# A head's division planned one round later, behind other heads' maxima, in a two-block transformer kernel

## The chip, the cores and the metric

The kernel runs on one core of one Trainium2 chip. The metric is the device time of one execution in microseconds; lower is better. The names of the engines in the rows are PE (TensorE matrix products), PEld (its weight loads), DVE (VectorE), ACT (ScalarE), POOL (GpSimd) and SP (SyncE, which issues the transfers).

## The reference

In short, `reference(...)` runs two transformer blocks, one after the other, on one sequence of 256 tokens of width 1024, in float32. The first block has two layers. Each is a mixer with three kinds of heads (six causal softmax heads called moba, four difference heads, six stick-breaking heads) and then cross attention of four heads to a memory of 256 rows:

```
q0..: p = softmax(q @ k.T * scale + mask);          o = p @ v          # moba, cross
diff: p = softmax(q1 @ k1.T) - lam * softmax(q2 @ k2.T);  o = p @ v    # difference heads
stick: z = q @ k.T * scale; log_beta = -softplus(-z); log_rest = log_beta - z
       o = exp(log_beta + sums of later log_rest, masked) @ v          # stick-breaking
```

The second block works on 272 tokens (16 meta tokens in front): feed-forward, an even mixer (eight softmax heads over keys picked by an index score and a top-k, and eight retention heads), feed-forward twice, an odd mixer (eight windowed softmax heads with a sink, and average pooling over 2, 4, 8 and 16 rows), feed-forward.

## The kernel before

**Tiles and products.** Activations stay on the chip, transposed (features on partitions). Weights stream in as tiles of 128 columns. ScalarE rounds a tile to `w_hi` (L1284), VectorE makes the rest `w_lo` (L1393), and TensorE runs 24 products for each tile (L1178 to L1180): hi by hi, hi by lo, lo by hi, for eight chunks of 128 rows. VectorE evicts the result, mostly with a scaling by the norm (L1404).

**The plan.** A Python planner writes one list of steps. Every engine walks this list and runs its own part of each step, in the order of the list; between engines there are semaphores only. So where a step stands in the list fixes its place in the queue of each engine that has a part in it. Buffers are rings (eight PSUM banks, five `probs`, six `stats` rows, three `stick` buffers), and a ring entry is handed on with the marks after which it is free.

**Rounds.** `weave` plans a mixer in rounds. In each round every running unit (a head and a block of 128 query rows, with usually three running) goes forward to its next `yield`, and then the filler plans one weight tile, whose products are meant to lie beside the units' work. When the tiles are used up the rounds go on without them; this is called the drain.

**A softmax head** is `attend`. Its steps are `scores`, `weigh`, `turn` and `mix`:
- `scores`: product (PE L1221); row maximum (DVE L1464 without a mask, L1467 with one); its negative times the scale, called the shift (DVE L1384; with a sink L1385 comes ahead of it); exponentials and their sum (ACT L1333).
- `weigh`, the division: VectorE waits for the exponentials, adds the sink's (L1480), takes the reciprocal (L1482) and multiplies the row by it (L1384, `prob<-prob,stat`).
- `turn`, two rounds later: transposes (PE L1231), copied by ScalarE (`prob_t`, L1284).
- `mix`: product with the values (PE L1237), copied by ScalarE.

In the kernel before, `weigh` is planned in the same round as `scores`, so VectorE's division stands directly behind the same head's maximum and shift:

```
            w = add("weigh", p=p, stat=st_, nq=nq, nk=nk, sink=sink, exp=st.exp, inv=sig("inverse"), done=sig("weighed"))
            ...
            stats.free[si] = [w.done]
            yield True
            yield True
            for m in turn_and_mix(p, w.done, nq, kblocks, values, v_marks, place, write):
```

**A difference head** has two maxima, one shift, two exponentials (ACT L1339), and the division with its two shares (DVE L1495 and the three instructions after it), all in one step `diff`. **A stick head** has in one step `stick` ScalarE's magnitude, exponential and logarithm, VectorE's lower part (L1385), its two logs (L1507, L1388), and GpSimd's mask (L1576). Two rounds later comes `stick_between`.

Other lines in the rows: L1568 and L1570 are GpSimd's two instructions that rotate queries and keys (the second adds `turn_qk`, which VectorE makes at L1416); L1534 is the retention heads' product with a decay table; L1524 and L1526 are the passes of the top-k search; L1547 and L1388 `od_pooled` are the running sums of pooling, and L1278 the product with their result.

Of the kernel before, what the change touches and what calls it, by code (L numbers as in the profile page):

```python
# [217 lines left out]
def program(nc, ins, out, where, ewhere):  # L218
    ctx = ExitStack()
    with ctx:  # L220
# [293 lines left out]
        def attend(q, k, qk_marks, nq, nk, kblocks, bias, bias_marks, scale, values, v_marks, place, write, sink=None):  # L514
            while not (probs.open() and psum.open() and stats.open()):
                yield True
            b, o, free = psum.take()
            pi, p, pfree = probs.take()
            si, st_, sfree = stats.take()
            st = add("scores", q=q, k=k, nq=nq, nk=nk, o=o, p=p, stat=st_, bias=bias, sink=sink, scale=scale,  # L520
                     ready=flat(qk_marks), free=flat(free), pfree=flat(pfree), sfree=flat(sfree), bias_ready=flat(bias_marks),
                     scored=sig("scored"), top=sig("row_max"), shift=sig("shift"), exp=sig("exp"))
            psum.free[b] = [st.exp if bias is None else st.top]
            w = add("weigh", p=p, stat=st_, nq=nq, nk=nk, sink=sink, exp=st.exp, inv=sig("inverse"), done=sig("weighed"))
            if sink is not None:
                st["sink_max"], w["sink_total"] = sig("sink_max"), sig("sink_total")
            stats.free[si] = [w.done]
            yield True
            yield True
            for m in turn_and_mix(p, w.done, nq, kblocks, values, v_marks, place, write):  # L530
                probs.free[pi] = [m] if m else None
                yield True
# [112 lines left out]
        with ExitStack() as s1:  # L645
# [97 lines left out]
            for l in range(DEPTH):  # L743
# [12 lines left out]
                def diff_unit(hd, qb, l=l, mixed_marks=mixed_marks, r_dqk=r_dqk, r_dv=r_dv):  # L756
                    nk = P * (qb + 1)
                    t = hd // 2
                    while not (probs.open() and psum.open() and stats.open()):
# [9 lines left out]
                             top=[sig("row_max") for _ in range(2)], shift=sig("shift"),  # L769
                             exp=[sig("exp") for _ in range(2)], inv=sig("inverse"), lam_ready=lam_ready,  # L770
                             share=[sig("share") for _ in range(2)], done=sig("weighed"))
                    psum.free[b] = [st.top[1]]
                    stats.free[si] = [st.done]
                    yield True
                    yield True
# [15 lines left out]
                def stick_unit(hd, r_sqk=r_sqk, r_sv=r_sv, mixed_marks=mixed_marks):  # L791
# [9 lines left out]
                    psum.free[b] = [a.rest]  # L801
                    yield True
                    yield True
                    b2, o2, free2 = psum.take()
# [574 lines left out]
        def vector(eng):  # L1379
# [10 lines left out]
            for st in steps:  # L1390
# [94 lines left out]
                elif st.kind == "diff":  # L1485
# [6 lines left out]
                    w.wait_ge(st.top[1])  # L1492
                    scaled(stat[:, 2:4], stat[:, 0:2], -st.scale, ALU.mult).then_inc(S["shift"], 1)
                    w.wait_ge(st.exp[1])
                    eng.reciprocal(stat[:, 6:8], stat[:, 4:6]).then_inc(S["inverse"], 1)  # L1495
# [6 lines left out]
                elif st.kind == "stick":  # L1502
                    soft, log_beta, log_rest, z = st.st[:, 0, :], st.st[:, 1, :], st.st[:, 2, :], st.o[:, 0:384]
                    w.wait_ge(st.mag, *st.sfree)
                    scaled(log_beta, z, st.scale, ALU.mult, 0.0, ALU.min).then_inc(S["stick_low"], 1)
                    w.wait_ge(st.soft, st.low)
                    eng.tensor_tensor(log_beta, log_beta, soft, ALU.subtract).then_inc(S["stick_beta"], 1)  # L1507
# [49 lines left out]
        def gpsimd(eng):  # L1557
            w = Engine(eng, S)
            for st in steps:
# [11 lines left out]
                elif st.kind == "gate":  # L1571
                    w.wait_ge(st.e3)
                    eng.tensor_tensor(st.dst, st.dst, st.g, ALU.mult).then_inc(S["gated"], 1)
                elif st.kind == "stick":
                    w.wait_ge(st.rest, SETUP)
# [130 lines left out]
```

## Time and profile before

| | before |
|---|---|
| median of 3 runs | 1780.41 us (1779.86 to 1780.43) |
| profiled execution | 1780.15 us, its span 1778.4 us |
| mean granted clock of TensorE | 0.946 of 2.4 GHz |
| PE busy | 1655.7 us (93%) |
| DVE busy | 1022.5 us (57%) |
| ACT busy | 864.6 us (49%) |
| POOL busy | 415.7 us (23%) |

The busy times are sums over the span of one execution. A timeline row gives start, duration, engine, source line, operation, the output and inputs by the program's names, and in brackets how long the engine had been idle before it and what ended that. Several equal instructions in a row are put together, with their number behind x. The granted clock is given as a share of full speed: 1.00 is 2.4 GHz and 0.50 is 1.2 GHz.

### The profile page before, as it was taken

Reading aid. Unit: us, or ns where it says so; the run is one execution under the profiler, and the core shown is the slowest. Engines: PE = TensorE matmul, PEld = TensorE weight load, DVE = VectorE, ACT = ScalarE, POOL = GpSimd, SP = SyncE. Lnnn points to the kernel's source line nnn. Section 1 sums busy time; section 2 is a strip of 40 time slices with the busy share of each in tenths; the row PEclk is TensorE's granted clock in tenths of the full one; section 3 lists DMA queues with packets and bytes.
Section 4 is the critical chain, followed back from the end, with each engine's and each line's share of the span. In section 5 each row is a group of like instructions: output and inputs, shape, how many; then the busy total and the mean of one; then the engine's idle time right before and its main releaser. Section 6 shows DMA issues by size and latency. Waiting matters only on the chain. (4 is left out here: it accounts for less than half of the span.)

```text
span 1778.4 us, 30472 instructions
## 1 busy us (share of the span) xinstructions
PE 1655.7 (93%) x11933; PEld 1527.5 (86%) x11933; DVE 1022.5 (57%) x1933; ACT 864.6 (49%) x1688; POOL 415.7 (23%) x411
## 2 busy tenths in 40 slices
PE   3999879899896999999799999999999998899999
PEld 3888678888685999998678799999999997599999
DVE  4666655666665555546844455555565555556653
ACT  4455754455755444434364555444444445454442
POOL 4024251424244121111111242211211110132210
PEclk8899888999898999999799999999999999689999
DMA  5443242443232555643223245556555553135554
GB/s 180 125 135 102 91 131 86 146 135 102 90 95 95 173 171 165 188 157 100 72 94 110 88 137 178 169 174 172 175 178 178 167 183 114 36 127 183 186 182 141
DMA packets 73950, 245.02 MB, mean 138 GB/s; under 512 B 9168, under 2 KB 12496, under 8 KB 73808
## 3 DMA queue, kind: packets, MB, share of 16 engines
q1 hardware_dynamic: 73808, 243.08, 42.7%
q8 instruction: 95, 1.56, 0.4%
q14 instruction: 47, 0.39, 0.1%
HBM read 242.00 MB, written 1.05 MB: 137 GB/s over the span
## 5 line engine op out<-in xcount | busy, mean ns | idle before, releaser
L1178 PE MATMUL bank<-xa_hi,w_hi 128*128 128x272 f32 (+1 forms) x2136 | 632.4, 296 | 13.1 <-POOL xa_lo L1562 12.0
L1180 PE MATMUL bank<-xa_hi,w_lo 128*128 128x272 f32 (+1 forms) x2136 | 620.6, 291 | 0.0
L1179 PE MATMUL bank<-xa_lo,w_hi 128*128 128x272 f32 (+1 forms) x2136 | 618.8, 290 | 0.0
L1393 DVE TENSOR_TENSOR w_lo<-w_raw,w_hi 128x1024 fp32r<-128x1024 f32 (+2 forms) x472 | 571.4, 1213 | 67.1 <-ACT w_hi L1284 66.2
L1284 ACT ACTIVATE w_hi<-w_raw 128x1024 fp32r<-128x1024 f32 (+2 forms) x472 | 472.2, 1003 | 137.1 <-PE bank L1180 113.8
L1178 PEld LDWEIGHTS bank<-xa_hi,w_hi 128*128 128x128 f32 x2136 | 411.2, 192 | 31.6 <-issue 22.0
L1179 PEld LDWEIGHTS bank<-xa_lo,w_hi 128*128 128x128 f32 x2136 | 411.7, 193 | 0.7
L1180 PEld LDWEIGHTS bank<-xa_hi,w_lo 128*128 128x128 f32 x2136 | 411.2, 193 | 0.0
L1178 PE MATMUL bank<-ffn_hi,w_hi 128*128 128x272 f32 (+1 forms) x704 | 201.7, 287 | 0.0
L1179 PE MATMUL bank<-ffn_lo,w_hi 128*128 128x272 f32 (+1 forms) x704 | 201.3, 286 | 0.0
L1180 PE MATMUL bank<-ffn_hi,w_lo 128*128 128x272 f32 (+1 forms) x704 | 200.9, 285 | 0.0
L1562 POOL TENSOR_TENSOR ffn_lo<-whole,ffn_hi 128x272 fp32r<-128x272 f32 (+1 forms) x84 | 102.8, 1224 | 401.1 <-ACT ffn_hi L1284 401.1
L1178 PE MATMUL bank<-xb_hi,w_hi 128*128 128x256 f32 (+1 forms) x448 | 136.5, 305 | 18.1 <-DVE w_lo L1393 12.8
L1179 PEld LDWEIGHTS bank<-ffn_lo,w_hi 128*128 128x128 f32 x704 | 132.6, 188 | 0.0
L1180 PEld LDWEIGHTS bank<-ffn_hi,w_lo 128*128 128x128 f32 x704 | 132.4, 188 | 0.0
L1178 PEld LDWEIGHTS bank<-ffn_hi,w_hi 128*128 128x128 f32 x704 | 132.3, 188 | 0.0
L1179 PE MATMUL bank<-xb_lo,w_hi 128*128 128x256 f32 (+1 forms) x448 | 130.8, 292 | 0.0
L1180 PE MATMUL bank<-xb_hi,w_lo 128*128 128x256 f32 (+1 forms) x448 | 130.7, 292 | 0.0
L1284 ACT ACTIVATE ffn_hi<-whole 128x272 fp32r<-128x272 f32 (+1 forms) x88 | 37.7, 428 | 176.9 <-DVE whole L1515 176.9
L1388 DVE SCALAR_TENSOR_TENSOR h<-bank,h 128x256 f32<-128x256 f32 (+1 forms) x80 | 34.5, 431 | 141.6 <-PE bank L1180 141.5
L1562 POOL TENSOR_TENSOR xa_lo<-whole,xa_hi 128x272 fp32r<-128x272 f32 (+1 forms) x62 | 61.0, 993 | 217.3 <-ACT xa_hi L1284 217.3
L1178 PEld LDWEIGHTS bank<-xb_hi,w_hi 128*128 128x128 f32 x448 | 89.3, 199 | 24.8 <-DVE w_lo L1393 13.4
(252 smaller groups left out, 2203.5 us busy)
## 6 DMA issues: line engine op xcount, KB each, us to landing
w_raw<-in_ffn_in SPq DMA_DIRECT2D x176, 512.0 KB, 3.4
w_raw<-in_ffn_out SPq DMA_DIRECT2D x64, 512.0 KB, 3.6
w_raw<-in_w_in SPq DMA_DIRECT2D x48, 512.0 KB, 3.3
w_raw<-in_ev_in SPq DMA_DIRECT2D x41, 512.0 KB, 3.3
w_raw<-in_ffn_out SPq DMA_DIRECT2D x32, 384.0 KB, 4.0
w_raw<-in_w_out SPq DMA_DIRECT2D x16, 512.0 KB, 3.3
w_raw<-in_od_in SPq DMA_DIRECT2D x10, 512.0 KB, 3.4
w_raw<-in_w_xk SPq DMA_DIRECT2D x8, 512.0 KB, 4.8
```

The costliest lines, as they stand in the source:

```text
L1178: eng.matmul(o, w_h, a_h, start=first, stop=False)
L1179: eng.matmul(o, w_h, a_l, start=False, stop=False)
L1180: return eng.matmul(o, w_l, a_h, start=False, stop=last)
L1284: return eng.activation(o, i, ACT.Copy)
L1388: return eng.scalar_tensor_tensor(out=o, in0=a, scalar=s, in1=b, op0=op0, op1=op1)
L1393: eng.tensor_tensor(st.dst, st.src, st.hi.bitcast(F32), ALU.subtract).then_inc(S["lo"], 1)
L1562: eng.tensor_tensor(st.lo, st.y, st.hi.bitcast(F32), ALU.subtract).then_inc(S["split_g"], 1)
```

## The change

The division leaves the round of its scores and is planned in the next round, in all three kinds of heads. In `attend` the `yield` goes ahead of `weigh`. In the difference head the division becomes a step of its own, `diff_weigh`, and in the stick head the two logs (with GpSimd's mask) become `stick_logs`. The rounds in which the transposes, `stick_between` and the products with the values are planned are the same as before. A stats row, and the bank of a stick head, are given back by an instruction that comes one round later.

```diff
@@ attend
             psum.free[b] = [st.exp if bias is None else st.top]
+            if sink is not None:
+                st["sink_max"] = sig("sink_max")
+            yield True
             w = add("weigh", p=p, stat=st_, nq=nq, nk=nk, sink=sink, exp=st.exp, inv=sig("inverse"), done=sig("weighed"))
             if sink is not None:
-                st["sink_max"], w["sink_total"] = sig("sink_max"), sig("sink_total")
+                w["sink_total"] = sig("sink_total")
             stats.free[si] = [w.done]
-            yield True
             yield True
@@ diff_unit
-                             exp=[sig("exp") for _ in range(2)], inv=sig("inverse"), lam_ready=lam_ready,
-                             share=[sig("share") for _ in range(2)], done=sig("weighed"))
+                             exp=[sig("exp") for _ in range(2)])
                     psum.free[b] = [st.top[1]]
+                    yield True
+                    st = add("diff_weigh", nk=nk, p=p, stat=st_, exp=st.exp, lam=st.lam, inv=sig("inverse"),
+                             lam_ready=lam_ready, share=[sig("share") for _ in range(2)], done=sig("weighed"))
                     stats.free[si] = [st.done]
-                    yield True
                     yield True
@@ stick_unit
                     psum.free[b] = [a.rest]
                     yield True
+                    add("stick_logs", o=o, st=st_, scale=a.scale, soft=a.soft, low=a.low, beta=a.beta, rest=a.rest,
+                        masked=a.masked)
                     yield True
@@ vector
                     scaled(stat[:, 2:4], stat[:, 0:2], -st.scale, ALU.mult).then_inc(S["shift"], 1)
+                elif st.kind == "diff_weigh":
+                    nk, stat = st.nk, st.stat
                     w.wait_ge(st.exp[1])
...
                     scaled(log_beta, z, st.scale, ALU.mult, 0.0, ALU.min).then_inc(S["stick_low"], 1)
+                elif st.kind == "stick_logs":
+                    soft, log_beta, log_rest, z = st.st[:, 0, :], st.st[:, 1, :], st.st[:, 2, :], st.o[:, 0:384]
                     w.wait_ge(st.soft, st.low)
@@ gpsimd
-                elif st.kind == "stick":
+                elif st.kind == "stick_logs":
                     w.wait_ge(st.rest, SETUP)
```

No instruction is added or removed, and the orders of TensorE, ScalarE and SyncE are the same in both kernels. In the changed kernel the line numbers are higher by 5 in VectorE's helpers and in `weigh` (L1384 is L1389, L1393 is L1398, L1404 is L1409, L1482 is L1487), and by 9 further down.

This is VectorE's queue at the end of cross attention (the last four of the eight units; moba_k is the name of the buffer that the last query tile goes to). Before:

```order
L1404 TENSOR_TENSOR moba_k<-bank,rstd 128x256
L1393 TENSOR_TENSOR w_lo<-w_raw,w_hi 128x512
L1464 TENSOR_REDUCE stat<-bank 128x1
L1384 TENSOR_SCALAR stat<-stat 128x1
L1482 RECIPROCAL stat<-stat 128x1
L1384 TENSOR_SCALAR prob<-prob,stat 128x256
L1464 TENSOR_REDUCE stat<-bank 128x1
L1384 TENSOR_SCALAR stat<-stat 128x1
L1482 RECIPROCAL stat<-stat 128x1
L1384 TENSOR_SCALAR prob<-prob,stat 128x256
```

The same place in the changed kernel:

```order
L1398 TENSOR_TENSOR w_lo<-w_raw,w_hi 128x512
L1487 RECIPROCAL stat<-stat 128x1
L1389 TENSOR_SCALAR prob<-prob,stat 128x256
L1487 RECIPROCAL stat<-stat 128x1
L1389 TENSOR_SCALAR prob<-prob,stat 128x256
L1469 TENSOR_REDUCE stat<-bank 128x1
L1389 TENSOR_SCALAR stat<-stat 128x1
L1469 TENSOR_REDUCE stat<-bank 128x1
L1389 TENSOR_SCALAR stat<-stat 128x1
L1487 RECIPROCAL stat<-stat 128x1
L1389 TENSOR_SCALAR prob<-prob,stat 128x256
L1487 RECIPROCAL stat<-stat 128x1
```

The divisions of the pair of units before have moved behind the tile's lower half, and the last two maxima now stand together, ahead of both of their divisions.

VectorE's queue in the odd mixer, at the last round that has a weight tile, from the shift of a head with 144 keys. Before:

```order
L1384 TENSOR_SCALAR stat<-stat 128x1
L1480 TENSOR_TENSOR stat<-stat 128x1
L1482 RECIPROCAL stat<-stat 128x1
L1384 TENSOR_SCALAR prob<-prob,stat 128x144
L1384 TENSOR_SCALAR whole<-bank,cols 128x256
L1404 TENSOR_TENSOR od_raw<-bank,rstd 128x272
L1547 TENSOR_TENSOR od_run<-od_raw 128x271
L1547 TENSOR_TENSOR od_run<-od_run 128x269
L1547 TENSOR_TENSOR od_run<-od_run 128x265
L1547 TENSOR_TENSOR od_run<-od_run 128x257
L1388 SCALAR_TENSOR_TENSOR od_pooled<-od_run,od_raw 128x256
L1393 TENSOR_TENSOR w_lo<-w_raw,w_hi 128x1024
```

In the changed kernel:

```order
L1389 TENSOR_SCALAR stat<-stat 128x1
L1389 TENSOR_SCALAR whole<-bank,cols 128x256
L1409 TENSOR_TENSOR od_raw<-bank,rstd 128x272
L1556 TENSOR_TENSOR od_run<-od_raw 128x271
L1556 TENSOR_TENSOR od_run<-od_run 128x269
L1556 TENSOR_TENSOR od_run<-od_run 128x265
L1556 TENSOR_TENSOR od_run<-od_run 128x257
L1393 SCALAR_TENSOR_TENSOR od_pooled<-od_run,od_raw 128x256
L1398 TENSOR_TENSOR w_lo<-w_raw,w_hi 128x1024
L1485 TENSOR_TENSOR stat<-stat 128x1
L1487 RECIPROCAL stat<-stat 128x1
L1389 TENSOR_SCALAR prob<-prob,stat 128x144
```

The three instructions of the division have gone from ahead of the pooling's sums to behind the next tile's lower half.

GpSimd's queue in the first mixer, where the tiles of the moba heads are rotated beside the first stick heads. Before:

```order
L1570 TENSOR_TENSOR moba_k<-moba_k,turn_qk 128x256
L1576 TENSOR_TENSOR stick<-stick,consts 128x384
L1568 TENSOR_TENSOR moba_q<-raw_qk,rope_cos 128x256
L1570 TENSOR_TENSOR moba_q<-moba_q,turn_qk 128x256
L1576 TENSOR_TENSOR stick<-stick,consts 128x384
L1568 TENSOR_TENSOR moba_k<-raw_qk,rope_cos 128x256
L1570 TENSOR_TENSOR moba_k<-moba_k,turn_qk 128x256
```

In the changed kernel:

```order
L1579 TENSOR_TENSOR moba_k<-moba_k,turn_qk 128x256
L1577 TENSOR_TENSOR moba_q<-raw_qk,rope_cos 128x256
L1579 TENSOR_TENSOR moba_q<-moba_q,turn_qk 128x256
L1585 TENSOR_TENSOR stick<-stick,consts 128x384
L1577 TENSOR_TENSOR moba_k<-raw_qk,rope_cos 128x256
L1579 TENSOR_TENSOR moba_k<-moba_k,turn_qk 128x256
```

The first stick head's mask stands one rotation later, and the second one's, which stood ahead of the last rotation of a key, now stands behind it.

## Rows read from the trace of the kernel before

**Rows 1.** The page: busy times, and the chain that ended last

```profile
PE 1655.7 (93%) x11933; PEld 1527.5 (86%) x11933; DVE 1022.5 (57%) x1933; ACT 864.6 (49%) x1688; POOL 415.7 (23%) x411
...
PE 39%; DVE 2%; ACT 1%; issue 1%; POOL 0%; ACTq 0%; DVEq 0%
```

**Rows 2.** VectorE by line: busy us, mean ns | idle before, releaser

```profile
L1482 DVE RECIPROCAL stat<-stat 128x1 f32<-128x1 f32 (+1 forms) x80 | 13.0, 163 | 48.8 <-ACT prob L1333 48.2
...
L1495 DVE RECIPROCAL stat<-stat 128x2 f32<-128x2 f32 x16 | 2.7, 166 | 16.9 <-ACT prob L1339 16.9
...
L1480 DVE TENSOR_TENSOR stat<-stat 128x1 f32<-128x1 f32 x16 | 2.5, 159 | 13.0 <-ACT prob L1333 13.0
```

**Rows 3.** TensorE's waits: us in total, times, longest us

```profile
PE bank L1221 <- POOL moba_k L1570: 6.5, 4, 2.1
...
PE bank L1278 <- DVE od_pooled L1388: 3.9, 1, 3.9
```

**Rows 4.** Timeline of cross attention in layer 1, PE and DVE

```profile
524.81 0.92 PE L1221 MATMUL bank<-cross_k,moba_q 128*128 128x256 f32 x3 [0.93 <-DVE moba_q L1404]
...
539.32 0.44 PE L1231 MATMUL bank<-consts,prob 128*128 128x128 f32 x2 [0.45 <-DVE prob L1384]
541.02 0.44 PE L1231 MATMUL bank<-consts,prob 128*128 128x128 f32 x2 [1.27 <-DVE prob L1384]
...
538.71 0.16 DVE L1482 RECIPROCAL stat<-stat 128x1 f32<-128x1 f32 x1 [0.63 <-ACT prob L1333]
...
540.41 0.16 DVE L1482 RECIPROCAL stat<-stat 128x1 f32<-128x1 f32 x1 [0.63 <-ACT prob L1333]
```

**Rows 5.** Window of filled rounds: length, busy of PE, PEld, DVE, ACT, POOL; then PEclk

```profile
900.00:920.00 20.00, 20.00 (x141) 16.02 (x140) 8.84 (x25) 12.55 (x40) 3.83 (x5) 1.00 0.27 91
```

**Rows 6.** Timeline beside the first stick heads, POOL, DVE and PE

```profile
112.30 1.00 POOL L1576 TENSOR_TENSOR stick<-stick,consts 128x384 f32<-128x384 f32 x1 [1.64 <-DVE stick L1388]
...
114.13 1.52 POOL L1570 TENSOR_TENSOR moba_k<-moba_k,turn_qk 128x256 f32<-128x256 f32 x1
...
112.90 0.42 DVE L1416 TENSOR_TENSOR turn_qk<-bank,rope_sin 128x256 f32<-128x256 f32 x1 [0.68 <-PE bank L1213]
...
115.75 0.46 PE L1221 MATMUL bank<-moba_k,moba_q 64*128 64x128 f32 x2 [1.23 <-POOL moba_k L1570]
```

**Rows 7.** Timeline of the even mixer's first division, DVE and PE

```profile
877.35 0.16 DVE L1482 RECIPROCAL stat<-stat 128x1 f32<-128x1 f32 x1 [0.58 <-ACT prob L1333]
...
879.65 0.38 PE L1231 MATMUL bank<-consts,prob 128*128 128x128 f32 x2
...
884.97 0.57 PE L1178 MATMUL bank<-xa_hi,w_hi 128*128 128x272 f32 x1 [0.71 <-DVE stat L1467]
```

**Rows 8.** Timeline of the even mixer's drain, DVE and PE

```profile
1012.34 0.59 DVE L1534 TENSOR_TENSOR prob<-bank,ev_decay 128x416 f32<-128x416 f32 x1 [3.24 <-issue]
...
1017.98 0.69 PE L1237 MATMUL bank<-prob_t,ev_av 128*64 128x128 f32 x2 [2.21 <-ACT prob_t L1284]
```

**Rows 9.** Timeline of the odd mixer's last filled rounds, DVE and PE

```profile
1509.82 0.16 DVE L1480 TENSOR_TENSOR stat<-stat 128x1 f32<-128x1 f32 x1 [0.76 <-ACT prob L1333]
...
1515.86 0.16 DVE L1480 TENSOR_TENSOR stat<-stat 128x1 f32<-128x1 f32 x1 [0.87 <-ACT prob L1333]
...
1522.63 0.16 DVE L1480 TENSOR_TENSOR stat<-stat 128x1 f32<-128x1 f32 x1 [0.76 <-ACT prob L1333]
...
1515.32 0.38 PE L1278 MATMUL bank<-od_pooled,od_mix 128*128 128x256 f32 x1
...
1526.85 0.80 PE L1278 MATMUL bank<-od_pooled,od_mix 128*128 128x256 f32 x1 [3.91 <-DVE od_pooled L1388]
```

**Rows 10.** Windows of the odd mixer, columns as in rows 5

```profile
1525.00:1526.00 1.00, 0.00 (x0) 0.00 (x0) 0.93 (x3) 0.00 (x0) 0.11 (x1) 0.97 0.00 0
1526.00:1527.00 1.00, 0.15 (x1) 0.15 (x1) 0.96 (x3) 0.00 (x0) 0.00 (x0) 0.50 0.00 0
...
1527.00:1566.00 39.00, 36.93 (x119) 20.49 (x120) 13.96 (x65) 16.70 (x63) 2.92 (x4) 0.50 0.05 14
```

More of the change, by code:

```diff
@@ L1502, in vector @@
                 elif st.kind == "stick":
-                    soft, log_beta, log_rest, z = st.st[:, 0, :], st.st[:, 1, :], st.st[:, 2, :], st.o[:, 0:384]
+                    log_beta, z = st.st[:, 1, :], st.o[:, 0:384]
                     w.wait_ge(st.mag, *st.sfree)
                     scaled(log_beta, z, st.scale, ALU.mult, 0.0, ALU.min).then_inc(S["stick_low"], 1)
+                elif st.kind == "stick_logs":
+                    soft, log_beta, log_rest, z = st.st[:, 0, :], st.st[:, 1, :], st.st[:, 2, :], st.o[:, 0:384]
                     w.wait_ge(st.soft, st.low)
```

## The prediction

> **What bounds the kernel now.** I began with the page: the busy shares and the chain that ended last. TensorE works 93% of the span, VectorE 57%, and of the shares of the chain 39% lie on TensorE and 2% on VectorE [rows 1]. So a change that moves VectorE's instructions about, and adds or removes none, can only pay where TensorE stands still for something that VectorE makes.
>
> Then VectorE's groups by line, for what the divisions cost that engine. The first instruction of a division waits for the exponentials: 48.8 us over 80 reciprocals (L1482), 13.0 us over 16 sums with a sink (L1480), 16.9 us over 16 reciprocals of the difference heads (L1495), together 78.7 us, 0.6 to 1.1 us at a time [rows 2]. That is what the change aims at. These are waits of VectorE; they count only where TensorE is behind them.
>
> Third, the view of TensorE's waits by cause, for what stands behind them. There are few: 6.5 us for rotated moba keys out of GpSimd in four places, 3.9 us once for the pooled rows of the odd mixer [rows 3], and 0.45 + 1.27 us for the divided probabilities in cross attention of layer 1 [rows 4]. In the rounds that have a weight tile to fill with, nothing is left to gain: from 900 to 920 us, in such rounds, TensorE is busy 20.00 of 20.00 us [rows 5]. An eviction that comes 0.6 us sooner there gives a bank back that nobody waits for. So I walked through the places where TensorE stops, and put the new order of VectorE and GpSimd beside them.
>
> **The change part by part.** Nothing is added or removed on any engine, no transfer moves, and the orders of TensorE, ScalarE and SyncE are the same row for row. The sum is made against the profiled execution, 1780.15 us (span 1778.4); the median of three runs is 1780.41, 0.26 above it.
>
> *Cross attention, layer 1.* The last two heads of this stage have no tile behind them. VectorE finds head seven's maximum, waits 0.63 us for its exponentials (538.71), divides, and only then finds head eight's maximum; the second wait, 0.63 again, is at 540.41 [rows 4]. In the new order both maxima come first, so head eight's goes into the first wait: the maximum and its shift are over at about 538.6, its exponentials end at about 539.4, and its division at about 540.0 where it was 541.0. The first transpose stays (539.32), the second comes 1.0 us sooner and keeps 0.2 to 0.3 of its 1.27 us. Before them, the eviction of a query tile stood behind a division that ran past the tile's end, and TensorE waited 0.93 us for it [rows 4]; without the division ahead it begins 0.35 us sooner, and in the next round TensorE's shorter wait gives some 0.15. **Term: 1.5 us**, between 1.0 (the pieces at the tiles come to nothing) and 2.2 (both transposes stop waiting, 1.72, and the 0.5 besides).
>
> *Stick-breaking beside the moba keys.* In the trace GpSimd applies the second head's mask (112.30, 1.00 us, after a wait of 1.64 for VectorE's logs) ahead of the key's rotation; its last addition begins at 114.13, and the scores wait 1.23 us for it. That addition needs VectorE's turned rows, ready at 112.90 + 0.42 = 113.32 [rows 6]. In the new order the mask stands behind the rotation, so the addition starts at 113.3: 0.8 us sooner. The same pattern is in layer 1. **Term: 2 x 0.8 = 1.6 us**, between 0 (if the mask of the head before, which is still ahead, takes the place of this one) and 2.5 (both waits gone).
>
> *Even mixer.* Here VectorE itself is full, and this is the place that speaks against the change. After the wait at 877.35 come the division, an eviction, a weight tile's lower half, a bias and two passes of the top-k search. The transpose at 879.65 found its probabilities long divided [rows 7]. In the new order that division stands behind all of them. Taking out the two waits of 0.58 us brings the lower half forward by 0.95 (it then waits for ScalarE), and the division ends near 882.0: TensorE gets a **new wait of about 2.3 us** at this transpose. Before, however, it stood still a little later (two waits, the last of them ahead of the tile at 884.97 [rows 7]). Following the transposes, scores and retention products with the durations that they have, I get the tile at 884.7 to 885.1. **Term: 0**, between a gain of 0.7 (the wait at 884.97 goes) and a loss of 1.0.
>
> *Drain of the even mixer.* At 1012.34 VectorE waits until the decay table has landed, 3.24 us. The last long division, which used to be done by then, now stands behind that product and ahead of nothing that it could hide under: one reciprocal and one multiplication, 0.5 us, before the last maximum. TensorE waits 2.21 us at 1017.98 for what comes out of that chain [rows 8]. **Term: a loss of 0.5 us**, between 0 and 0.9.
>
> *Odd mixer.* VectorE runs behind TensorE here: three rounds in a row have the wait for exponentials (0.76, 0.87, 0.76 us), and behind the last one the evictions and the running sums that make the pooled rows, for which TensorE waits 3.91 us [rows 9]. Without them VectorE gains until it meets TensorE: the eviction behind the second wait starts at 1515.86 + 0.67 (the rest of that division) = 1516.53 and needs the product that ends at 1515.32 + 0.38 = 1515.70, so no more than 0.83 is gained up to there; the third wait adds 0.76. The divisions do not leave the stretch (one from the round before comes in for each that goes out), so they give nothing more. Pooled rows come 1.6 us sooner. **Term: 1.6 us**, between 0.8 (the last wait alone) and 2.4 (all three).
>
> *The clock at that place.* In this kernel's rows the granted clock falls from 2.4 to 1.2 GHz while TensorE waits: 0.97 in 1525:1526, 0.50 in 1526:1527, and it stays at 0.50 through the 39 us that follow [rows 10]. If it falls at the same moment, TensorE works from about 1525.25 to 1525.96 at full clock, on what took it twice as long: **0.7 us more**, between 0 and 1.
>
> The Trainium skill, "TensorE: Matmul & The Clock Gate", section "HAM oscillation — how this bites in real kernels", says that a wait between pieces of work lets TensorE's clock drop, so that the next piece starts cold. The rows of the odd mixer agree: the clock fell inside the wait of 3.91 us. By that rule alone a wait made shorter by 1.6 us might not drop the clock at all, and the new wait in the even mixer might drop it there; both are among the rivals below.
>
> *What costs nothing, and under what.* Filled rounds: a division now ends one tile's lower half and one maximum later, but the transpose comes a whole round after that, behind a tile of 24 products. In layer 0 the stage of cross attention ends ahead of a longer wait of TensorE, for GpSimd's sums of squares (the longest of its kind in the kernel). Drains behind the mixers: TensorE or the last maximum sets the pace, and the last head has no other to stand behind. The bank that the stick logs hold, and the statistics rows, are given back a round later, in rings that the plan still finds open, since the orders of TensorE and ScalarE don't change.
>
> **Sum.** -(1.5 + 1.6 + 0 + 1.6 + 0.7) + 0.5 = -4.9 us, so 1780.15 - 4.9 = **1775.2 us**. All ends together would be 1771 (a gain of 2.2 + 2.5 + 0.7 + 2.4 + 1.0) and 1780 (1.0 + 0.8 gained, 1.9 lost); they will not all fall one way, and I give the likeliest case 1773 to 1778.
>
> **The rivals.**
> *Every wait only moves.* ScalarE's exponentials or the next lower half come due where the division was, and the places above give half a microsecond each at most. For it: TensorE's waits that touch a division directly are 1.72 us in 1778, and three of my five gains rest on a neighbour that becomes free. Against: in the odd mixer VectorE has no other wait left in that stretch. About 1779.
>
> *The clock holds, and a small gain becomes a large one.* If it does not fall inside the shortened wait of the odd mixer, the drain's 39 us, with TensorE busy 36.93 us at 0.50 [rows 10], run at 2.4 GHz. At most half of the 36.93 goes, 18; the round trips over VectorE and ScalarE don't shrink, and I take 14: about 1761. If it only falls later, what took 8 us at half clock takes 4 for each 4 us of delay: about 1771. For it: the wait would end near 1525.25, ahead of the moment at which the clock fell (about 1525.95 [rows 10]). Against: that fall follows on idle time before it, and 2.3 us of that remain.
>
> *Slower: transposes wait for late divisions.* This is the mechanism of 879.65 in other rounds. Wherever VectorE is full, the division sits behind an eviction, a lower half and a maximum, some 2 us; where the transpose comes sooner than that, each round pays what is missing. To decide the sign it must take back 4.9 us and 3.6 more: 8.5 us, or 0.5 us in 17 of the 96 heads with a softmax. For it: the even mixer does it once, and if the clock falls in that new wait, what follows it runs at half pace as well. Against: TensorE has work between the division and the transpose in every filled round. About 1784.
>
> **How the numbers follow.** No change and this one can be told apart from about 0.2%, 3.6 us. Chances: my forecast 0.52; every wait only moves 0.21; the clock holds in part 0.13 and through the drain 0.07; slower 0.07. The range is to leave out the clock held through the drain (0.07), the slower case (0.07) and a little of the second: 1768 to 1779.7. Faster by more than 0.2% means under 1776.8: six sevenths of my case and both clock cases, 0.64. Within: the rest of mine and nearly all of "only moves", 0.28. Slower by more than 0.2%: 0.08.
>
> **What the new profile would show.** Right: VectorE's wait at its reciprocals and sums falls from 78.7 us to under 30; the second transpose of cross attention waits 0.3 us at most; the scores beside the stick mask wait 0.4 and not 1.2; the product of the pooled rows starts 1.6 us sooner against the round before, near 1522.7 (1526.85 less these 1.6, and less the 2.6 gained before it); a new wait of about 2.3 us for probabilities in the even mixer; TensorE's busy time the same but for the clock. Wrong: more than one new wait of that kind; a different stretch at 0.50; or less than half of each gain where I put it.

## The result: slower by 0.44%

The changed kernel takes 1788.54 us in the median of 5 runs (1787.02 to 1789.01), the kernel before 1780.43 (1779.86 to 1780.91). The ratio is 1.0044, with a 95% interval of 1.0029 to 1.0058. I had forecast 1775.2 and given "slower" 8 in 100.

The profiled execution took 1788.74 us, its span 1786.9, 8.5 more than before. These are the lines of its page that answer to [rows 1], and the divisions of [rows 2] in VectorE's groups by line:

```profile
PE 1663.7 (93%) x11933; PEld 1534.6 (86%) x11933; DVE 1021.9 (57%) x1933; ACT 862.6 (48%) x1688; POOL 407.0 (23%) x411
...
PE 40%; DVE 1%; ACT 1%; issue 1%; POOL 0%; ACTq 0%
```

```profile
L1487 DVE RECIPROCAL stat<-stat 128x1 f32<-128x1 f32 (+1 forms) x80 | 12.4, 155 | 0.7
...
L1502 DVE RECIPROCAL stat<-stat 128x2 f32<-128x2 f32 x16 | 2.5, 158 | 2.3 <-ACT prob L1344 2.3
L1485 DVE TENSOR_TENSOR stat<-stat 128x1 f32<-128x1 f32 x16 | 2.5, 156 | 7.0 <-ACT prob L1338 7.0
```

The change did what it says: VectorE's wait for exponentials went from 78.7 us to 10.0. And TensorE is busy 8.0 us longer with the same instructions, which is nearly all of the loss. It ran at the lower clock for longer: its mean granted clock is 0.942 where it was 0.946. The view of its waits says where to look:

```profile
PE bank L1242 <- ACT prob_t L1289: 9.9, 11, 2.7
...
PE bank L1252 <- POOL stick L1585: 4.2, 4, 1.7
...
PE bank L1226 <- POOL moba_k L1579: 4.1, 2, 2.1
...
PE bank L1236 <- DVE prob L1389: 3.1, 4, 2.2
PE bank L1283 <- DVE od_pooled L1393: 2.5, 1, 2.5
```

The waits of [rows 3] shrank as worked out (moba keys 6.5 to 4.1, pooled rows 3.9 to 2.5). The second line is new: a stick head's second part (`stick_between`, PE L1252; L1247 before) waits for GpSimd's mask. I then took TensorE's products, whose order is the same in both kernels, and wrote down how much later each begins than before. In us, from the starts in the two timelines:

| product of TensorE | start before | start after | later by |
|---|---|---|---|
| layer 0: stick scores beside the last moba head | 182.52 | 181.28 | -1.24 |
| stick_between | 191.74 | 192.67 | +0.93 |
| product with values after the next tile | 196.67 | 200.69 | +4.02 |
| end of the mixer (sums of squares) | 216.97 | 221.40 | +4.43 |
| cross attention, sums of squares | 251.10 | 256.73 | +5.63 |
| layer 1: scores beside the mask | 382.42 | 386.55 | +4.13 |
| product with values ahead of it | 457.76 | 462.75 | +4.99 |
| stick_between | 458.40 | 465.53 | +7.13 |
| product with values after the next tile | 463.33 | 473.53 | +10.20 |
| end of the mixer (sums of squares) | 483.62 | 494.23 | +10.61 |
| cross attention, sums of squares | 517.76 | 529.66 | +11.90 |
| cross attention, last product with values | 541.55 | 551.76 | +10.21 |
| even mixer, first scores | 869.40 | 879.25 | +9.85 |
| even mixer, last products with values | 1017.98 | 1027.83 | +9.85 |
| odd mixer, pooled rows | 1526.85 | 1535.92 | +9.07 |
| drain of the odd mixer | 1531.72 | 1540.13 | +8.41 |

So two short stretches, one in each layer, lose 5.3 us (-1.24 to +4.02) and 5.2 us (+4.99 to +10.20), together more than the whole loss. The drain of each mixer loses another 0.4, and 1.2 and 1.3 go behind the two drains; the rest of the program wins. Here is the first stretch in the changed kernel, VectorE, then GpSimd, then TensorE:

```profile
188.35 1.23 DVE L1398 TENSOR_TENSOR w_lo<-w_raw,w_hi 128x1024 fp32r<-128x1024 f32 x1 [1.17 <-ACT w_hi L1289]
189.49 0.15 DVE L1487 RECIPROCAL stat<-stat 128x1 f32<-128x1 f32 x1
189.68 0.80 DVE L1389 TENSOR_SCALAR prob<-prob,stat 128x256 f32<-128x256 f32 x1
190.40 0.55 DVE L1516 TENSOR_TENSOR stick<-stick 128x384 f32<-128x384 f32 x1
190.98 0.56 DVE L1393 SCALAR_TENSOR_TENSOR stick<-bank,stick 128x384 f32<-128x384 f32 x1
...
191.62 1.00 POOL L1585 TENSOR_TENSOR stick<-stick,consts 128x384 f32<-128x384 f32 x1 [1.28 <-DVE stick L1393]
...
192.67 0.70 PE L1252 MATMUL bank<-stick,consts 128*128 128x256 f32 x2 [1.70 <-POOL stick L1585]
```

And in the kernel before, the same head's mask, and TensorE without a wait:

```profile
188.22 1.02 POOL L1576 TENSOR_TENSOR stick<-stick,consts 128x384 f32<-128x384 f32 x1 [3.10 <-DVE stick L1388]
...
191.74 0.60 PE L1247 MATMUL bank<-stick,consts 128*128 128x256 f32 x2
```

Before, the mask was done at 189.24, 2.5 us ahead of the product that needs it. In the new order the two logs stand behind a tile's lower half (which itself waits 1.17 us for ScalarE) and behind a moba head's division, and the mask ends at 192.62, as the product begins. Nothing else stands between 190.9 and 192.67 on TensorE. Then the clock goes. Windows of the changed kernel (us, busy of PE, PEld, DVE, ACT, POOL, granted clock, DMA share, GB/s), and the same length of the kernel before:

```profile
192.00:193.00 1.00, 0.33 (x2) 0.30 (x3) 1.00 (x3) 0.88 (x3) 0.62 (x1) 1.00 0.21 82
193.00:194.00 1.00, 1.00 (x6) 0.90 (x4) 0.70 (x1) 0.92 (x4) 0.24 (x1) 0.62 0.00 0
194.00:200.00 6.00, 5.94 (x26) 5.27 (x25) 2.21 (x8) 2.73 (x7) 2.46 (x3) 0.50 0.26 89
200.00:202.00 2.00, 2.00 (x14) 1.65 (x14) 1.21 (x2) 0.72 (x2) 0.00 (x0) 0.98 0.00 0
```

```profile
190.00:196.00 6.00, 5.94 (x44) 5.15 (x44) 5.15 (x12) 4.96 (x11) 2.93 (x3) 1.00 0.26 91
```

TensorE is busy 5.94 of 6 us in both, with 26 products in the one and 44 in the other: it runs at 1.2 GHz from about 193.2 to 200.0. The waits (1.70, and 0.20 at a transpose ahead of it) put the product back by 2.2 us, the clock behind them puts the work back by some 3.1 more, 0.5 at once and 2.6 up to the end of the next tile. The second time, at 465.53, the wait is again 1.70 us, and the loss 2.1 and 3.1.

### The profile page after: what moved, and what is told of

Same layout as the page of the kernel before. It is cut to its first block and busy times, and to the rows that moved or that the text cites. A ratio compares the mean times of both kernels' runs of the same rounds, so it can differ in the third digit from the quotient of the medians.

```text
span 1786.9 us, 30472 instructions
## 1 busy us (share of the span) xinstructions
PE 1663.7 (93%) x11933; PEld 1534.6 (86%) x11933; DVE 1021.9 (57%) x1933; ACT 862.6 (48%) x1688; POOL 407.0 (23%) x411
## 5 line engine op out<-in xcount | busy, mean ns | idle before, releaser
L1398 DVE TENSOR_TENSOR w_lo<-w_raw,w_hi 128x1024 fp32r<-128x1024 f32 (+2 forms) x472 | 571.0, 1213 | 80.2 <-ACT w_hi L1289 79.9
L1393 DVE SCALAR_TENSOR_TENSOR h<-bank,h 128x256 f32<-128x256 f32 (+1 forms) x80 | 34.5, 431 | 144.3 <-PE bank L1185 144.2
```

The source lines that it names most:

```text
L1393: return eng.scalar_tensor_tensor(out=o, in0=a, scalar=s, in1=b, op0=op0, op1=op1)
L1398: eng.tensor_tensor(st.dst, st.src, st.hi.bitcast(F32), ALU.subtract).then_inc(S["lo"], 1)
```

## The experiments

How far an execution can be trusted had to be found first. On the chip of E1 to E4 the kernel before spread from 1776 to 1789 us in 35 executions (median 1780.54), many near 1780 and some near 1786, so I read the medians and the ratios, and from the profiles only waits, and differences that come back in several of them. Theory A is that the late mask makes the loss; theory B, the divisions that stand behind a tile's lower half; theory C, that the clock's falls are drawn anew in each execution.

**E1, only the stick logs late.** All divisions are back in their old round; VectorE's and GpSimd's parts of `stick_logs` stay as in the change (here only the place in the plan):

```diff
@@ stick_unit
                     psum.free[b] = [a.rest]
                     yield True
+                    add("stick_logs", o=o, st=st_, scale=a.scale, soft=a.soft, low=a.low, beta=a.beta, rest=a.rest,
+                        masked=a.masked)
                     yield True
```

> Only the stick heads' logs (and with them GpSimd's mask) go one round later; all divisions stay where they were. Theory A (the loss is the late mask: TensorE's product of stick_between waits for it, and the clock falls there): TensorE waits for the mask again in both layers, by 0.7 to 1.7 us, and the time is above 1782; if the clock falls in both waits, 1788 to 1792. Theory B (the loss comes from the divisions that stand behind a tile's lower half): no wait for the mask above 0.5 us beyond the place near 117, and 1778 to 1780.

Measured: 1778.41 us (12 runs), ratio 0.9974 (0.9960 to 0.9988), faster, and in theory B's range. Waits for the mask: 0.8 us in two places, those of 0.4 beside the scores. The product in question begins with no wait, at full clock:

```profile
190.28 0.60 PE L1249 MATMUL bank<-stick,consts 128*128 128x256 f32 x2
...
192.00:200.00 8.00, 7.94 (x54) 6.61 (x54) 6.88 (x20) 4.62 (x12) 3.77 (x5) 1.00 0.27 89
```

Theory A as I had put it fell: late logs by themselves make no mask that is late by more than 0.4 us. This part of the change is a gain.

**E2, all divisions late, the stick logs early** (the diff of E1 left out of the changed kernel).

> All divisions (softmax and difference heads) one round later, the stick heads' logs as before. Theory A: the two waits of 1.7 us for the mask and the half clock behind them are gone, which gives back 5.6 us in each layer: 1776 to 1779. Theory B: the loss stays, 1786 to 1789.

Measured: 1782.89 us (1781.04 to 1785.77), ratio 1.0004 (0.9990 to 1.0018): no difference that can be told. The median lies between the two expectations and meets neither; by the ratio, the loss is gone without the logs as well. The late divisions are not free in the same place, though. TensorE waits twice there, 1.16 us together, and comes out 1.3 us later in each layer, but at full clock:

```profile
190.49 0.43 PE L1240 MATMUL bank<-prob_t,moba_v 128*64 128x128 f32 x2 [0.67 <-ACT prob_t L1287]
191.41 0.44 PE L1234 MATMUL bank<-consts,prob 128*128 128x128 f32 x2 [0.49 <-DVE prob L1387]
...
192.00:200.00 8.00, 7.88 (x51) 6.21 (x50) 6.46 (x14) 6.56 (x17) 3.52 (x4) 1.00 0.35 122
```

**E3, only the softmax heads' divisions late** (the lines on the sink's marks are left out here).

```diff
@@ attend
+            yield True
             w = add("weigh", p=p, stat=st_, nq=nq, nk=nk, sink=sink, exp=st.exp, inv=sig("inverse"), done=sig("weighed"))
             stats.free[si] = [w.done]
-            yield True
             yield True
```

> Only the divisions of the softmax heads one round later. Theory A: 1776 to 1780, cross attention of layer 1 shorter by 1.5 us, even mixer by some 0.8, both kept. Theory B: 1784 or more.

Measured: 1785.25 us (1780.41 to 1786.29), ratio 1.0013 (0.9999 to 1.0027). The median lies in theory B's range, while the ratio puts the loss at 0.13%, of 0.44% to be explained. Inconclusive on its own: its profile is that of its fastest execution (1780.41), and its longest wait for divided probabilities is 1.4 us. It has the two waits of E2 (0.68 and 0.49 us) and the same 1.3 us lost, again at full clock.

**E4, only the difference heads' divisions late** (`diff_weigh` as in the change, the rest undone).

> Only the divisions of the difference heads one round later. Theory A: 1780 within 1.5 us, except if the clock falls at another point of the two drains; then up to 1.2 us a layer more. Theory B, since these are the longest divisions (4 instructions) in the drains: 1783 or more.

Measured: 1785.23 us (1779.68 to 1789.45), ratio 1.0016 (0.9999 to 1.0033). In the drain of both layers a product waits 1.74 and 1.24 us for its transposed probabilities where the kernel before waits 0.69 and 0.37, and each drain loses 0.7 us in this profile. The median lies in theory B's range here too; whether the two waits cost anything in the median was not settled.

So neither the logs nor the divisions by themselves make the loss of 0.44%, and together they do. That left the pair: the logs stand **behind a moba division**.

**E5, the changed kernel again**, on one chip with E6 to E8.

> The changed kernel unchanged, on the same chip as the others, for how much of the difference is the place where the clock falls in one execution. Theory A (two new waits for the mask, with the clock falling in both): 1787 to 1789 in nearly every execution, waits of 1.7 us for the mask again, 0.50 behind them. Theory C (the clock falls at places that change from execution to execution, and the loss is a draw of it): a spread of 1780 to 1789 as wide as that of the kernel before.

Measured: 1789.95 us (1787.84 to 1793.32, 9 runs), ratio 1.0052 (1.0035 to 1.0069). The loss is not theory C: the fastest of the 9 executions (1787.84) is slower than 25 of the 26 of the kernel before on that chip. The waits of 1.71 and 1.70 us for the mask are there again, and products shift by 2.2 and then 3.1 us at both places, as in the first profile.

**E6, the pair alone**: stick logs late, and of the divisions only the moba heads'. Of the edit to the changed kernel this shows the two places that matter; `late` is False for all other heads, whose `yield` stays behind `weigh`, and the difference heads' division is back in its old round.

```diff
@@ attend
-            yield True
+            if late:
+                yield True
             w = add("weigh", p=p, stat=st_, nq=nq, nk=nk, sink=sink, exp=st.exp, inv=sig("inverse"), done=sig("weighed"))
@@ moba_unit
-                                  [mv[:, j, hd * 64:(hd + 1) * 64] for j in range(qb + 1)], r_mv, (p0, 64), write)
+                                  [mv[:, j, hd * 64:(hd + 1) * 64] for j in range(qb + 1)], r_mv, (p0, 64), write, late=True)
```

> The stick logs late, and of the divisions only those of the moba heads; difference heads, cross attention, even and odd mixer as before. Theory A, in the form that it has after the stick logs alone cost nothing (the mask is late only where a late moba division stands ahead of the logs in VectorE's queue): waits of 1.7 us for the mask in both layers, the clock falling behind them, and all of the loss: 1786 to 1791, worse than the changed kernel by what the other stages gain. If the pair is harmless: 1778 to 1780.

Measured: 1794.04 us (1792.75 to 1797.85), ratio 1.0079 (1.0057 to 1.0101). All of the loss and more, and more than was expected. The gains of the other stages are missing here (cross attention alone gave 1.7 in the changed kernel); that they are the whole difference isn't shown. The trace shows the same wait and the same clock:

```profile
193.15 0.70 PE L1254 MATMUL bank<-stick,consts 128*128 128x256 f32 x2 [1.70 <-POOL stick L1585]
...
192.00:200.00 8.00, 6.79 (x28) 6.00 (x29) 5.32 (x16) 5.02 (x12) 3.71 (x4) 0.62 0.28 103
```

**E7, stick logs, cross attention and odd mixer late** (`late=True` in `cross_unit` and `window_unit` instead).

> The stick logs late, and of the divisions only those of cross attention and the odd mixer, which have no stick heads beside them. Theory A: no wait for the mask above 0.5 us; 1778.4 of the stick logs alone less 1.5 (cross attention) and 0.7 to 1.5 (odd mixer): 1775 to 1777. If late divisions cost by themselves: 1780 or more.

Measured: 1777.34 us (1771.56 to 1782.72), ratio 0.9985 (0.9969 to 1.0002). That is 0.3 above the range expected, and the interval holds 1. No long wait for the mask. In cross attention of layer 1 the late divisions give back some 1.7 us, but 3.4 us at half clock ahead of them cost 1.4, and the stage is only 0.3 shorter. The odd mixer gains 1.35 us at the pooled rows and 0.66 behind them, but 1.7 us were lost ahead of it.

**E8, the changed kernel with `stick_between` one more round later**, so that the mask has its round back.

```diff
@@ stick_unit
                     add("stick_logs", o=o, st=st_, scale=a.scale, soft=a.soft, low=a.low, beta=a.beta, rest=a.rest,
                         masked=a.masked)
                     yield True
+                    yield True
                     b2, o2, free2 = psum.take()
```

> The changed kernel, with the stick heads' second part (the sums over later keys) planned one more round later, so that the mask has a round again. Theory A: the waits of 1.7 us for the mask go, and with them most of the 11 us: 1777 to 1781, if the stick buffers, held a round longer, don't add rounds. If the loss is only the division's delay in VectorE's queue it stays: 1786 to 1789.

Measured: 1781.34 us (1778.65 to 1786.75), ratio 1.0003 (0.9987 to 1.0019). None of the waits for the mask is left, and with the round between logs and product restored most of the loss is gone (the median is 0.3 above theory A's range). Some new waits are there: 2.55 us in each drain, for transposed probabilities, and 0.71 us in each layer where the long wait was, for the bank that the late logs hold.

**E9, one division of each layer put back**: that of the last moba head's second block, two instructions directly ahead of the logs (`late` is True for all other heads).

```diff
@@ moba_unit
-                                  [mv[:, j, hd * 64:(hd + 1) * 64] for j in range(qb + 1)], r_mv, (p0, 64), write)
+                                  [mv[:, j, hd * 64:(hd + 1) * 64] for j in range(qb + 1)], r_mv, (p0, 64), write,
+                                  late=(hd, qb) != (MOBA_H - 1, 1))
```

> The changed kernel, with one division of each layer's mixer back in its old round: that of the last moba unit (head 5, second block), a reciprocal and a multiplication which stand directly ahead of the stick logs in VectorE's queue where the mask is late. Theory A: both waits of 1.7 us for the mask go or fall under 0.5 us, the clock doesn't fall behind them, and 5 us in each layer come back: 1776 to 1781. If many small delays make the loss and that place only shows them: 1785 or more.

Measured: 1783.07 us (1780.73 to 1787.95), ratio 1.0017 (1.0006 to 1.0029). By the ratios of E5 and E9, moving two instructions per layer gives back two thirds of the loss (0.35 of 0.52%), but not all; the median lies between the two expectations, and the wait didn't fall under 0.5 us:

```profile
192.08 0.70 PE L1255 MATMUL bank<-stick,consts 128*128 128x256 f32 x2 [1.07 <-POOL stick L1588]
...
188.66 1.23 DVE L1401 TENSOR_TENSOR w_lo<-w_raw,w_hi 128x1024 fp32r<-128x1024 f32 x1 [1.09 <-ACT w_hi L1292]
...
192.00:200.00 8.00, 7.86 (x43) 6.92 (x44) 5.57 (x11) 5.40 (x14) 2.74 (x4) 0.79 0.26 87
```

The second row says what is left. Here VectorE's lower half starts 1.6 us ahead of the end of TensorE's tile (190.25), as in the changed kernel; in E1 it starts 3.2 us ahead (186.49, tile to 189.72). It waits for ScalarE's `w_hi`, which stands behind the exponentials of a head whose maximum VectorE found only after the *previous* moba division. So the mask is late by two steps: the division ahead of the logs, and one more, a round earlier, which goes round over ScalarE.

**E10, the kernel before again, one execution.**

> The kernel before once more, for a second profile of it. The waits of TensorE for data are the same to 0.1 us; where the clock falls in the drains and around the ends of stages may differ, and the time with it, by 5 us up or down.

Measured: 1780.04 us. Every product begins within 0.25 us of its time in the first profile, except those from 254 to 258 us, which come up to 1.4 us sooner: the first profile has a short stretch at half clock there, and this one has none. So the table above compares against a trace that comes back.

**E11, the changed kernel with the moba divisions early**, all else late (`late=False` in `moba_unit`).

> The changed kernel with all 12 divisions of the moba heads of each layer back in their old round; stick logs, difference heads, cross attention, even and odd mixer stay late. The pair theory (late stick logs behind late moba divisions; with only the last division early the wait shrank from 1.70 to 1.07 us, because the division before it still delayed a maximum, and by it ScalarE's w_hi): no wait for the mask above 0.5 us and full clock behind it, 1777 to 1782. If the difference heads, the even mixer or the odd mixer hold a part of the loss: 1783 to 1786.

Measured: 1779.03 us (1774.25 to 1780.02, 12 runs), ratio 0.9987 (0.9975 to 0.9999). Against the ratio of 1.0052 in E5, the 12 moba divisions of each layer, if they are early, give 0.65%, some 11 us (by ratios, since E5 ran on another chip). No wait at this product, and full clock:

```profile
191.41 0.60 PE L1255 MATMUL bank<-stick,consts 128*128 128x256 f32 x2
...
192.00:200.00 8.00, 7.88 (x52) 6.24 (x51) 6.43 (x15) 5.43 (x15) 3.46 (x4) 1.00 0.19 67
```

**E12, stick logs and cross attention late.**

> The stick logs and the divisions of cross attention late, nothing else. Stick logs alone measured 0.9974 of the kernel before; cross attention took 1.3 us off in every profile that had it late. Both kept: 1776 to 1777.5, and less spread than with the odd mixer late as well. If the clock takes the gain of cross attention back: 1778 to 1779.

Measured: 1781.12 us (1774.93 to 1784.44), ratio 0.9994 (0.9979 to 1.0008). Below the kernel before only in part of the executions; it missed its expectation. Its profile is the slowest of the 12. TensorE runs at half clock in it in two rounds of the even mixer, where this kernel's order is that of E7 on every engine, and E7's profile has full clock there. The first time a product that waits for VectorE's decay table waits longer in E12. First E12, then E7, at the same products (the windows begin within 0.2 us of them):

```profile
893.97 0.73 PE L1279 MATMUL bank<-prob,ev_bv 128*128 128x272 f32 x2 [1.32 <-DVE prob L1544]
...
894.00:902.00 8.00, 8.00 (x35) 7.29 (x35) 2.73 (x9) 2.94 (x9) 2.02 (x1) 0.57 0.21 66
944.00:950.00 6.00, 6.00 (x28) 5.69 (x29) 0.93 (x5) 1.85 (x4) 0.18 (x1) 0.56 0.25 87
```

```profile
892.85 0.85 PE L1279 MATMUL bank<-prob,ev_bv 128*128 128x272 f32 x3 [0.41 <-DVE prob L1544]
...
893.00:901.00 8.00, 8.00 (x55) 6.36 (x55) 4.12 (x10) 5.53 (x21) 2.79 (x2) 1.00 0.26 83
939.00:945.00 6.00, 6.00 (x42) 5.06 (x42) 2.91 (x9) 2.79 (x7) 2.01 (x3) 1.00 0.28 87
```

The waits are 1.32 and 0.41 us the first time and 0.83 and 0.66 the second, so part of what differs is the wait ahead; with the clock behind it each time costs E12 3 to 4 us. One profile of each doesn't say how much of the spread between executions that is.

The best that can be claimed is E1, the stick logs alone: 0.26% faster than the kernel before, with an interval that ends below 1 (that of E11 does too, by 0.0001).

## Why the prediction was wrong

**The step that failed** is in the paragraph on what costs nothing: "The bank that the stick logs hold, and the statistics rows, are given back a round later, in rings that the plan still finds open". I followed what the late logs give back, a bank, and what their late mask lets by, the moba keys. I never followed who waits for the mask. `stick_between` stayed in its round, so the chain of two logs on VectorE and a mask on GpSimd, 0.55 + 0.56 + 1.00 us, had one round where it had two, and a tile's lower half and a moba head's division at its head. The runs showed in its place a wait of 1.70 us of TensorE in each layer, and 5.3 and 5.2 us lost there. E8 gave the round back and E11 and E1 took away what stands ahead of the logs; each removed the waits of 1.7 us. In the even mixer I did this work for one transpose and was right; for the stick heads I did not do it at all.

**The second half of the failure is the price.** By the table the two waits, with the small ones beside them, cost 4.3 us, and with the clock at half behind each the two places cost 10.5; they undo all gains. My text priced the clock only as a gain (0.7 us, and the second rival) and in the slower rival by half a sentence. The Trainium skill, "TensorE: Matmul & The Clock Gate", section "HAM oscillation — how this bites in real kernels", describes this form, the next piece of work starting cold after a wait, in an example whose waits for transfers take about 3 to 5 us. The traces here agree with the form, behind shorter waits: the clock was 0.50 behind the waits of 1.70 us and, for some 3.4 us, behind those of 1.07 in E9. It stayed at 1.00 behind the 0.67 and 0.49 us of E2. I asked this only of the waits that I knew, and not as the price of any that I might have missed.

**The slower rival** had the right form, a late step of VectorE in front of TensorE, and the point from which it decides (8.5 us to take back). It looked for many small waits at transposes; the two that decided were at the stick heads. Small ones of its kind were there as well, 1.3 us lost in each layer of E2 and E3. The first rival, that every wait only moves, and the second, that the clock holds, did not come. Of the signs that I had named for being wrong, a different stretch at 0.50 came, once behind each of the two waits.

**The terms.** Most of them came near what I gave, so they are not where the forecast failed.
- Cross attention, 1.5: measured 1.7 in the changed kernel (+11.90 to +10.21), 1.7 to 1.8 in six of the other profiles that have it late (E2, E3, E8, E9, E11 and E12). In E5 and E7 a stretch at half clock within the stage left 0.1 and 0.3 of it. The two transposes of [rows 4], which waited 0.45 and 1.27, now go together:

```profile
550.70 0.98 PE L1236 MATMUL bank<-consts,prob 128*128 128x128 f32 x4 [0.46 <-DVE prob L1389]
```

- Stick mask and moba keys, 2 x 0.8: the scores no longer wait at all (1.23 in [rows 6]), a gain of 1.2 to 1.5, but 0.6 of it is given back four us later, where the first head's mask is late:

```profile
113.77 0.49 PE L1226 MATMUL bank<-moba_k,moba_q 64*128 64x128 f32 x2
...
117.69 0.48 PE L1252 MATMUL bank<-stick,consts 128*128 128x256 f32 x1 [0.40 <-POOL stick L1585]
```

  Net 0.6 to 0.9 in each layer. The row of 117.69 is the small form of what went wrong at 192.67.
- Even mixer, 0, with a new wait of 2.3 us: the wait is there, 2.19 us, and the tile at 884.97 [rows 7] begins at 895.28, 10.31 later where the products ahead of it were 9.85 late. A loss of 0.5 there; within my bounds. In the other profiles that have this division late the wait is 1.4 to 1.7 us.

```profile
891.37 0.44 PE L1236 MATMUL bank<-consts,prob 128*128 128x128 f32 x2 [2.19 <-DVE prob L1389]
```

- Its drain, a loss of 0.5: the wait at 1017.98 of [rows 8] went from 2.21 to 2.74 us.
- Odd mixer, 1.6: the pooled rows' wait of [rows 9] is 2.50 instead of 3.91, 1.4 us less. The clock term, 0.7: not there. The products up to 1540.13 do gain another 0.66 us, but because a wait of 0.59 for transposed probabilities at 1531.72 is gone; that the size fits is luck. And in the rounds before them TensorE ran at half clock for some 3.5 us, behind a wait for a query tile of 1.57 us that was 1.36 before, and 1.8 us were lost, in this profile, in E5, in E7 and in E11, and not in E2, E3, E8 and E9, which have the same order there. The clock fell in the shortened wait all the same, some 1.2 us ahead of the product where it was 0.9 in [rows 10], so the product ran at 0.50 as before, and so did the drain:

```profile
1534.00:1535.00 1.00, 0.00 (x0) 0.00 (x0) 0.93 (x3) 0.90 (x5) 0.60 (x1) 0.84 0.02 8
1535.00:1536.00 1.00, 0.08 (x1) 0.08 (x1) 0.97 (x3) 0.00 (x0) 0.12 (x1) 0.50 0.00 0
1536.00:1575.00 39.00, 37.52 (x122) 21.16 (x123) 14.96 (x68) 16.58 (x63) 2.91 (x4) 0.50 0.04 14
```

- The drains behind the mixers, 0: not quite. A product with the values of the difference heads waits 1.74 and 1.73 us for its transposed probabilities where it waited 0.69 and 0.37, and since shorter waits ahead of it give a part back, each drain loses 0.4 us. E4, with only these divisions late, loses 0.7 in each.

**Behind the drains** 1.2 and 1.3 us more are lost, at a clock that stays at half for 17.1 us where it was 13.7 before. E5, the same kernel, has the same 17.1 and 1.2 in layer 0, but 13.7 in layer 1, and there it loses nothing. First the changed kernel, then E5:

```profile
504.00:507.00 3.00, 3.00 (x15) 3.00 (x15) 1.60 (x3) 1.17 (x4) 0.56 (x2) 0.50 0.00 0
```

```profile
504.00:507.00 3.00, 2.96 (x25) 2.76 (x25) 1.92 (x3) 1.56 (x4) 0.94 (x2) 1.00 0.00 0
```

So in layer 1 this part belongs to the execution and not to the plan. It came in layer 0 in both profiles, and why it comes more often than before isn't shown.

**What stays open.** E3 and E4 have medians of 1785 with ratios of 1.0013 and 1.0016; whether the late divisions alone cost a tenth of a per cent wasn't settled.

## What to carry to other kernels

When a step goes later in a plan, follow not only what stands behind it in the queues but every step that waits for it, over all engines, and ask for each how many rounds it had and has. Price a new wait of the engine that bounds the kernel at more than its length: here waits of 1.9 us cost 3.1 more in the clock, while two of 0.67 and 0.49 us cost nothing there. A rule that moves all steps of a kind is worth splitting by kind: of this one the stick logs alone were worth 0.26%, and the moba divisions next to them cost some 11 us (E5 against E11).

## What the runs showed of the hardware

The same kernel took between 1776 and 1789 us in 35 executions, and profiles of kernels with equal orders in a stage differ by some 3 us in single rounds, by where TensorE's granted clock is 0.50 (0.57 against 1.00 in the windows of E12 and E7). Behind one drain it stayed at 0.50 for 17.1 us in one execution of the changed kernel and for 13.7 in another. I had taken the clock's falls for a property of the kernel. Some came back in every profile that I took, those behind the waits of 1.7 us among them; others did not.
